# Mixture-of-experts router chain: other filler products, and expert 0's gathered rows in two PSUM banks

## What was changed

Ahead of the gather one filler product of 512 columns stays of two; behind it 256 columns instead of 512; behind the transposes 384 instead of 512. Expert 0's rows are gathered in two parts of 256 columns for each half of the model dimension, the first into PSUM bank 5, the second into bank 3, and each part has its own signal. ScalarE evicts the first part, VectorE the second, behind everything of `select(0)`. The transposes of expert 0 wait for both. The other experts are as they were.

```diff
@@ tensor_program
             i.then_inc(*s_posn.up())
-            stay_busy(512, 512)
+            stay_busy(512)
...
-            gather(0)
+            e.wait_ge(*s_sel.of(0))
+            for part_ in range(2):
+                for h in range(2):
+                    for q in range(2):
+                        at = 512 * h + 256 * part_
+                        i = e.matmul(PS[5 - 2 * part_][CAP * h:CAP * h + CAP, 0:256], b.S[:, CAP * q:CAP * q + CAP],
+                                     X[:, q, at:at + 256], start=q == 0, stop=q == 1, skip_group_check=True)
+                i.then_inc(*s_xg.up(0, part_))
...
                     if ex:
                         e.wait_ge(*s_pwe.of(ex))
+                    else:
+                        e.wait_ge(*s_xtkr.of())
...
-                stay_busy(512)
+                stay_busy(256)
                 turn_gathered(0)
                 turn_weights()
                 turn_places(0)
-                stay_busy(512)
+                stay_busy(384)
@@ scalar_program
             def gathered(ex):
-                p = (6 if ex % 2 == 0 else 4) if ex else 5
-                e.wait_ge(*s_xg.of(ex))
+                to = b.xtok.rearrange("p (k c) -> p k c", k=4)
                 if ex:
+                    e.wait_ge(*s_xg.of(ex))
                     e.wait_ge(*s_xgt.of(ex - 1))
-                copy(b.xtok.rearrange("p (k c) -> p k c", k=4), in_fours(PS[p])).then_inc(*s_xtk.up(ex))
+                    copy(to, in_fours(PS[6 if ex % 2 == 0 else 4])).then_inc(*s_xtk.up(ex))
+                else:
+                    e.wait_ge(*s_xg.of(0, 0))
+                    copy(to[:, :, 0:64], in_fours(PS[5][:, 0:256])).then_inc(*s_xtk.up(0))
@@ vector_program
             select(0)
+            e.wait_ge(*s_xg.of(0, 1))
+            e.tensor_copy(b.xtok.rearrange("p (k c) -> p k c", k=4)[:, :, 64:128], in_fours(PS[3][:, 0:256])).then_inc(*s_xtkr.up())
             e.wait_ge(*s_flag.of())
```

More of the change, by code:

```diff
@@ L448, in build @@
         s_selw = signal("slots_weighted")
+        s_xtkr = signal("gathered_rows_right_evicted")
         s_xtk, s_xgt = signal("gathered_rows_evicted"), signal("gathered_turned")
@@ L1060, in gather @@
             def gather(ex):
-                p = (6 if ex % 2 == 0 else 4) if ex else 5
+                p = 6 if ex % 2 == 0 else 4
                 e.wait_ge(*s_sel.of(ex))
```

## What the kernel has to compute

```python
def _moe(h, router_w, router_b, w_gate, b_gate, w_up, b_up, w_down, b_down):
    logits = (h @ router_w + router_b).astype(jnp.float32)
    top_logit, top_e = lax.top_k(logits, TOP_K)
    top_w = jax.nn.softmax(top_logit, axis=-1)
    ...                                   # sort by expert, pad to blocks of one expert
    xb = h[buf_tok].reshape(n_blocks, MOE_BLOCK, h.shape[-1])
    def expert_block(args):
        xe, e = args
        gate = jnp.minimum(xe @ w_gate[e] + b_gate[e], SWIGLU_LIMIT)
        up = jnp.clip(xe @ w_up[e] + b_up[e], -SWIGLU_LIMIT, SWIGLU_LIMIT)
        act = (up + 1) * (gate * jax.nn.sigmoid(SWIGLU_ALPHA * gate))
        return act @ w_down[e] + b_down[e]
    yb = lax.map(expert_block, (xb, block_e)).reshape(-1, h.shape[-1])
    y = yb[dest] * sorted_w[:, None].astype(h.dtype)
    return jax.ops.segment_sum(y, sorted_tok, num_segments=t)
```

## Where the time went without the edit

| what | value |
|---|---|
| median of 3 runs | 1804.43 us (1804.14 to 1805.98) |
| the profiled execution | 1804.31 us, its span 1802.5 us |
| PE busy, DVE busy, ACT busy | 97%, 46%, 33% of the span |
| chain that ended last | PE 85%, DMA 11%, DVE 2%, ACT 2%, issue 1% |
| DMA queue of the weights | 558.70 MB, 76.6% of 16 engines' span |
| granted TensorE clock, 270 to 330 us | 1.00 in every stretch asked for |
| first product of expert 0 | starts at 296.46 us |

### Its profile

How to read it: one execution, slowest core, us unless ns; L and a number is a source line. 1 busy time by engine, 2 the same in 40 slices (tenths; PEclk the granted TensorE clock), 3 DMA queues, 4 the chain that set the end, 5 groups by cost and what they waited for, 6 DMA issues and landing times.

```text
span 1802.5 us, 22988 instructions
## 1 busy us (share of the span) xinstructions
PE 1747.1 (97%) x9334; PEld 1028.0 (57%) x9334; DVE 823.1 (46%) x1511; ACT 587.6 (33%) x1121; POOL 22.4 (1%) x59
## 2 busy tenths in 40 slices
PE   6999999999999999999999999999999999999999
PEld 4998885333333333333333332348888888888887
DVE  3888964122122211122212121244677776767776
ACT  4446662110111111111011110135554446664443
POOL 1020010000000000000000000000000000000000
PEclk9999999999999999999999999999999999999999
DMA  8666578999999999999999999996336546425550
GB/s 321 234 203 232 198 286 352 430 431 430 430 431 430 431 430 430 430 430 431 431 430 431 430 431 430 431 375 222 124 111 229 191 137 260 141 95 186 187 202 32
DMA packets 122044, 563.08 MB, mean 312 GB/s; under 512 B 7217, under 2 KB 53425, under 8 KB 97361
## 3 DMA queue, kind: packets, MB, share of 16 engines
q1 hardware_dynamic: 121104, 558.70, 76.6%
q10 hardware_dynamic: 832, 2.89, 0.4%
HBM read 560.52 MB, written 1.05 MB: 312 GB/s over the span
## 4 chain that ended last, share of the span: by engine, by line
PE 85%; DMA 11%; DVE 2%; ACT 2%; issue 1%; SPq 0%; DVEq 0%; ACTq 0%
PE ps L1131 19%; PE ps L1158 11%; PE ps L1423 9%; PE ps L679 8%; PE ps L680 8%; PE ps L681 8%; DMA ring<-in_w_up 5%; DMA arena<-in_w_up 5%; PE ps L1424 5%; PE ps L1093 3%; PE ps L1065 3%; PE ps L1006 1%; PE ps L793 1%; PE ps L1086 1%; DMA ring<-in_w_in 1%; DVE part L2140 1%
## 5 line engine op out<-in xcount | busy, mean ns | idle before, releaser
L2140 DVE TENSOR_TENSOR part<-ring,part 128x1024 fp32r<-128x1024 f32 (+2 forms) x300 | 320.9, 1088 | 140.3 <-ACT part L1552 139.6
L679 PE MATMUL ps<-part,part 128*128 128x512 f32 (+1 forms) x888 | 312.0, 351 | 5.4 <-DVE part L2140 3.1
L1552 ACT ACTIVATE part<-ring 128x1024 fp32r<-128x1024 f32 (+2 forms) x299 | 272.5, 945 | 88.8 <-DVE ring L2140 69.6
L680 PE MATMUL ps<-part,part 128*128 128x512 f32 (+1 forms) x888 | 301.4, 339 | 0.0
L681 PE MATMUL ps<-part,part 128*128 128x512 f32 (+1 forms) x888 | 301.0, 339 | 0.0
L1131 PE MATMUL ps<-ring,arena 128*64 128x512 f32 x1216 | 268.6, 595 | 5.4 <-DMA ring<-in_w_up 4.7
L1423 PE MATMUL ps<-part,part 128*128 128x512 f32 x704 | 250.5, 398 | 0.0
L2137 DVE TENSOR_SCALAR arena<-ps 128x512 f32<-128x512 f32 x64 | 44.3, 692 | 413.3 <-PE ps L1131 413.3
L1424 PE MATMUL ps<-part,part 128*128 128x256 f32 x704 | 197.8, 281 | 0.0
L1131 PEld LDWEIGHTS ps<-ring,arena 128*64 128x64 f32 x1216 | 84.7, 137 | 186.1 <-issue 172.6
L679 PEld LDWEIGHTS ps<-part,part 128*128 128x128 f32 x888 | 167.6, 189 | 32.7 <-issue 8.6
(11 more groups left out here) (280 smaller groups left out, 1507.7 us busy)
## 6 DMA issues: line engine op xcount, KB each, us to landing
ring<-in_w_down SPq DMA_DIRECT2D x39, 2048.0 KB, 31.6
ring<-in_w_up SPq DMA_DIRECT2D x38, 2048.0 KB, 32.3
ring<-in_w_gate SPq DMA_DIRECT2D x38, 2048.0 KB, 31.2
arena<-in_w_up SPq DMA_DIRECT2D x26, 2048.0 KB, 32.5
ring<-in_ffn_w_in SPq DMA_DIRECT2D x44, 1024.0 KB, 7.6
arena<-in_w_down SPq DMA_DIRECT2D x18, 2048.0 KB, 31.9
spare<-in_w_gate SPq DMA_DIRECT2D x13, 2048.0 KB, 31.1
arena<-in_w_gate SPq DMA_DIRECT2D x13, 2048.0 KB, 29.5
```

Of the source, the lines that this page charges most:

```text
L679: e.matmul(out, x[0], y[0], start=first, stop=False, skip_group_check=True)
L680: e.matmul(out, x[0], y[1], start=False, stop=False, skip_group_check=True)
L1552: return e.activation(out, src, ACT.Copy)
L2140: return e.tensor_tensor(out, x, y, op)
```

## Measured

About level: a run takes 0.14% more time than it did.

| what | before | after |
|---|---|---|
| median | 1804.66 us (21 runs, 1804.11 to 1807.05, and one of 3589 us) | 1808.04 us (21 runs, 1803.31 to 1810.31) |
| ratio of the runs | | 1.0014, 95% interval 1.0008 to 1.0019 |
| the profiled execution | 1804.31 us, span 1802.5 us | 1808.86 us, span 1806.7 us |

The change made the kernel slower: by 3.4 us at the median, by 0.14% in the ratio. Its runs fall into three groups: two at 1803.3 us, five at 1804.9 to 1805.3, and fourteen at 1807.4 to 1810.3.

The account below looks back on a forecast made before the run. It took TensorE's own queue, partly filler, as the last to end where the change acts; expert 0 starts 1.0 us sooner and the end follows: 1804.4 - 1.0 = 1803.4 us, range 1802.4 to 1804.8.

Parts of the forecast that it names:

- TensorE's fillers set the chain in front of expert 0's products: Router chain before expert 0: TensorE's queue, partly filler, ends last; less filler starts expert 0 1.0 us sooner, near 295.4 us.
- the VectorE eviction: Second half of expert 0's gathered rows: VectorE finishes select at 293.01 us, evicts in 0.4 us, done at 293.4.
- the gather would keep its length of 1.87 us: Expert 0's gather: moves as many columns, so its length stays; starts near 290.9 us, ends near 292.8.
- the hole in the weights' loads: DMA slices from 299.5 to 303.25 us: some 2.4 us of full rate lost, shrinks by about 1 us; stream ends as much sooner.
- The later stages only shift: Stages after the experts: they only move with the earlier end of the experts, leaving the 1.0 us gain whole.
- The rival that was named: Expert 0's products: less filler halves TensorE's clock for some 6 us, costing 3 us or more, 1806.4 us; no separate chance given.

## Review

### Why the prediction was wrong

The prediction was 1803.4 us (1802.4 to 1804.8). The change measured 1808.04 us, with the two quickest of its 21 runs at 1803.3. Point by point:

- **That TensorE's fillers set the chain in front of expert 0's products, and the change shortens it by 1.0 us: right.** From the place counts (the products of lines 1018 and 1020 before) to expert 0's first product it went from 7.39 to 6.42 us, 0.97 less. The step didn't ask which part of the change earns it: with the shorter fillers alone the chain is 6.49 us, with the split gather and the two evictions alone 7.44. The smaller steps held too: the VectorE eviction took 0.41 us where 0.4 was estimated, and ended at 293.88 us, ahead of TensorE, which reached the transposes at 294.05 us. That the gather would keep its length of 1.87 us was a little off: in twice as many products of half the columns it took 2.00 us.
- **That the hole in the weights' loads shrinks and the microsecond passes through the 900 us of the experts: right in the main.** From the place counts to the last products of the experts it went from 910.16 to 909.40 us, so 0.76 of the 0.97 us arrived; with the shorter fillers alone it was 909.40 us too. With these alone the kernel took 1803.78 us against 1804.61, 0.83 less, though ten runs don't part that from no change (ratio 0.9984 to 1.0004).
- **"The later stages only shift": wrong, and this is the step that failed.** It took a change of the instruction stream for a change of times alone. The change puts 13 more TensorE instructions ahead of the experts, and the jump that leaves the experts moved with them from place 204 to 217 of the 256 instructions that one load brings (by a count that leaves out what the runtime puts ahead). The jump took 0.35 us in the trace before and 5.81 us in the one after; TensorE then sat idle for 4.00 us, for nothing that a semaphore shows, and the next stage started 2.94 us late. That the number of instructions ahead is the cause, and not the gather, the fillers' columns or the earlier experts, is shown by two runs: the kernel before with one filler of 512 columns cut into four of 128, 12 instructions more with the same columns and the same chain (7.42 us), took 1808.83 us against 1804.61, with a jump of 5.85 us; and the shorter fillers alone, 4 instructions fewer with the experts just as early, kept the jump at 0.35 us. What in the shifted code makes the jump wait stays open: the jump and its target moved by the same number in every run. The Trainium skill ("Runtime: NRT & Kernel Launch", Instruction fetch mechanics) says that a taken branch to code outside the window that is loaded has to wait for a DMA of it. The trace agrees as far as the long jump goes, with 4.00 us of idle time ended by "issue" alone; but in the kernel before the same jump, over as many instructions, took 0.35 us, so here a wait of microseconds came only with the shift of 12 to 17 instructions.
- **The rival that was named, the clock falling to half over expert 0's products, 1806.4 us: it did not happen there.** The clock stayed at 1.00 from 280 to 300 us. It fell 900 us later, at 1206 us, behind the idle time of the jump: 0.79 as the mean of 1204 to 1212 us, some 3.4 us at 1.2 GHz. That goes with 1.35 us, the smaller part of the loss of 4.29 us; the larger is the late start of 2.94 us. That the rival's 1806.4 us lies nearer to the measured time than the forecast is luck.

The main cause, then: the stalled jump out of the experts' branch, 4.3 us where it strikes fully, against a gain of 0.8 to 1.0. It doesn't strike in every execution. Fourteen of the 21 runs of the kernel after are at 1807.4 us or more, against none of the 52 runs of the kernel before, whose highest is 1807.05 besides an outlier of 3589. The profiled executions of the four kernels whose jump was moved on by 12 to 17 instructions show two kinds: their jump took 5.8 to 5.9 us in two (1808.86 and 1810.14 us in all) and 0.7 to 0.8 us in two (1805.35 and 1805.21 us). The median of many runs goes by how often the jump stalls.

The range was too narrow for another reason as well. Its upper end, 1804.8 us, lies under many runs of the kernel before itself: eight of its first 21 are at 1805.5 to 1806.1 us rather than at 1804.4. In four kernels profiled on one chip, the shorter fillers alone among them, the clock was at 0.83 to 0.89 from 38 to 50 us, and the place counts were reached at 290.2 to 290.9 us, where the kernels before and after had a clock of 1.00 there and reached them at 289.1 and 289.6. A window of the kernel with the shorter fillers alone:

```profile
38.00:44.00 6.00, 3.79 (x29) 2.24 (x22) 2.92 (x3) 4.03 (x5) 0.00 (x0) 0.87 0.03 12
```

That drop goes with 0.6 to 1.8 us, and the page before, from an execution without it, did not show it. That the five runs of the kernel after at 1804.9 to 1805.3 us are of this kind fits the size, but none of them was profiled.

### What to carry to other kernels

Where a kernel has a branch, count the instructions that a change adds ahead of it on each engine: a jump is a place in the instruction stream, and everything behind the edit moves, however far away in time. When a small change costs what its own stage does not show, compare the two traces stage by stage from the end of that stage on, look for idle time that ends in "issue", and read the record of the jump itself. The most telling test is to change the number of instructions and nothing else, as cutting one filler in four did here; and since the shorter fillers alone brought 0.90 of the 0.97 us in the chain and left the jump at 0.35 us, they would be the half to keep.

### What the runs showed of the hardware that was not expected

- One jump took 0.35, 0.73, 0.82, 5.81 or 5.85 us in six profiled executions. At places 200 and 204 of 256 (by the count from the program's first instruction) it took 0.35 us both times, at 216 to 221 never less than 0.73.
- TensorE's instruction loads of 16 KB took 0.9 to 1.1 us each around the jump and started when it was at place 195 to 252 of 256, in 195 of 196 cases.
- With a hint for the jump in the program, 30 or 60 us ahead, half of the runs or more were at 1807.4 us or above all the same (medians 1806.8 and 1808.0 us). The two profiled executions at such times, of the change and of the kernel before with twelve more instructions, had a jump of 5.8 us or more.
- A gather of the same columns costs more in smaller products: sixteen passes of 256 columns took 2.00 us, eight of 512 took 1.87.
- An idle time of 4 us on TensorE was followed by some 3.4 us at 1.2 GHz in one execution. In another, after 4.05 us of idle time, the clock was at half in the whole window from 1208 to 1212 us.
